# Keys and values of a sparse attention branch from high and low parts, values of two heads in one matmul

**Trace summary.** One profiled execution on the slowest core, in us unless ns is written; L12 is line 12 of the kernel. 1 busy time (PEld: TensorE's weight loads), 2 busy tenths in 40 slices (PEclk: granted clock), 3 DMA queues, 4 the chain that ended last, 5 costly groups with the idle time before them and its releaser, 6 DMA issues. The chain is left out here.

```text
span 2074.0 us, 28557 instructions
## 1 busy us (share of the span) xinstructions
PE 2038.5 (98%) x10769; PEld 1764.4 (85%) x10769; DVE 1635.7 (79%) x3082; ACT 888.6 (43%) x1359; POOL 373.9 (18%) x297
## 2 busy tenths in 40 slices
PE   8999999999999999999999999999999999999998
PEld 6777788888877788789999999999998888888886
DVE  5688567666976445799999999888578888888887
ACT  5466445555234423533444444444334343333334
POOL 2000110000000001000222222222223443444440
PEclk9999999999999999999999999999999999999999
DMA  6512135541321122123788989999999999999993
GB/s 238 174 34 72 51 133 191 189 152 71 111 92 41 61 82 102 64 102 117 261 277 281 345 302 314 344 324 339 361 356 394 368 373 372 377 375 368 369 376 138
DMA packets 137432, 471.40 MB, mean 227 GB/s; under 512 B 10112, under 2 KB 59520, under 8 KB 111568
## 3 DMA queue, kind: packets, MB, share of 16 engines
q1 hardware_dynamic: 50512, 309.33, 41.0%
q0 software_dynamic: 36864, 134.23, 16.6%
q10 hardware_dynamic: 49920, 26.01, 4.3%
HBM read 416.97 MB, written 52.43 MB: 226 GB/s over the span
## 5 line engine op out<-in xcount | busy, mean ns | idle before, releaser
L157 PE MATMUL bank<-xhl,whl 128*128 128x384 f32 (+1 forms) x5256 | 1074.0, 361 | 16.6 <-DVE whl L544 8.6
L157 PEld LDWEIGHTS bank<-xhl,whl 128*128 128x128 f32 x5256 | 936.8, 188 | 103.3 <-issue 12.3
L311 DVE TENSOR_TENSOR whl<-raw,whl 128x1024 fp32r<-128x1024 f32 (+2 forms) x389 | 467.2, 1210 | 202.0 <-ACT whl L304 155.9
L157 PE MATMUL bank<-whl,ag 128*128 128x512 f32 x2304 | 526.4, 390 | 0.9 <-issue 0.8
L157 PEld LDWEIGHTS bank<-whl,ag 128*128 128x128 f32 x2304 | 431.4, 188 | 91.7 <-ACT whl L304 2.5
L304 ACT ACTIVATE whl<-raw 128x1024 fp32r<-128x1024 f32 (+2 forms) x389 | 394.2, 1032 | 83.1 <-PE bank L157 74.9
L2313 POOL DMA_INDIRECT row<-in_U_rows,row_at x128 | 149.2, 1166 | 599.3 <-DVE row L2326 431.6
L2313 POOL DMA_INDIRECT row<-in_V_rows,row_at x128 | 180.2, 1407 | 261.1 <-DVE y_tok L2342 231.8
L2342 DVE SCALAR_TENSOR_TENSOR y_tok<-row,row_a,y_tok 128x1024 f32<-128x1024 f32 x127 | 162.4, 1279 | 2.6
L2326 DVE SCALAR_TENSOR_TENSOR row<-row,h_tok 128x1024 f32<-128x1024 f32 x128 | 155.5, 1216 | 1.2 <-DMA row<-in_U_rows,row_at 1.2
L157 PE MATMUL bank<-yhl,whl 128*128 128x512 f32 x588 | 140.2, 395 | 5.5 <-DVE whl L311 5.1
(11 more groups left out here) (287 smaller groups left out, 1759.5 us busy)
## 6 DMA issues: line engine op xcount, KB each, us to landing
raw<-in_U SPq DMA_DIRECT2D x64, 1024.0 KB, 7.6
raw<-in_V SPq DMA_DIRECT2D x64, 1024.0 KB, 7.0
hidden<-h_both SPq DMA_DIRECT2D x32, 768.0 KB, 10.5
gates<-g_stage ACTq DMA_DIRECT2D x12, 2048.0 KB, 22.2
g_ring<-gates SPq DMA_DIRECT2D x32, 768.0 KB, 10.9
h_ring<-hidden SPq DMA_DIRECT2D x22, 768.0 KB, 8.1
raw<-in_w_ada SPq DMA_DIRECT2D x16, 1024.0 KB, 5.2
raw<-in_w_gla SPq DMA_DIRECT2D x12, 1024.0 KB, 4.9
```

Of the source, the lines that this page charges most:

```text
L157: return e.matmul(o, a, b, start=start, stop=stop, skip_group_check=True)
L311: e.tensor_tensor(lo[:, s], src[:, s], F(hi[:, s]), ALU.subtract).then_inc(dve_lo.of((i, half)))
```

**Timings so far.**

| what | measured |
|---|---|
| median of three runs | 2073.12 us |
| profiled execution, its own time | 2075.72 us |
| its span | 2074.0 us |
| TensorE (PE) busy, whole span | 2038.5 us, 98% |
| VectorE (DVE) busy | 1635.7 us, 79% |
| ScalarE (ACT) busy | 888.6 us, 43% |
| 594 to 712 us, the heads of the sparse branch: PE / DVE / ACT busy | 118.00 / 73.36 / 52.99 us |
| granted TensorE clock in that stretch, share of full speed | 1.00 |

**Computes.**

```python
c_kv = _rmsnorm(kv_raw, kv_norm_g)                       # latents, 256 wide
rel = relu(einsum('bqhd,bsd->bqhs', iqb, ik) * IDX_DIM ** -0.5)
score = where(key_pos <= t, einsum('bqh,bqhs->bqs', iwb * IDX_HEADS ** -0.5, rel), -inf)
_, idx = lax.top_k(score, k_sel)                         # 128 keys of 512
kv_sel = c_kv[idx]
q_lat = einsum('bqhd,hdc->bqhc', qb, w_uk)               # 8 heads of 128
logits = einsum('bqhc,bqkc->bqhk', q_lat, kv_sel) * DSA_HEAD_DIM ** -0.5 - slopes * dist
p = softmax(logits)
o = einsum('bqhc,hcd->bqhd', einsum('bqhk,bqkc->bqhc', p, kv_sel), w_uv)
```

**Modification.** Keys and values are now made from parts too. The weights of two heads are one item of 1024 columns (`w_ukuv`, four items in place of eight tiles) that goes through `raw` and is split like every other. The latents' high parts are copied by ScalarE, and their low parts made by VectorE, between the last gated product of the stage before and the last rounds of the choice; the first item's split stands there as well. Keys are three products per half of the latents; values are made for two heads at once, 256 columns wide, at the first head of each pair, into two banks. The splits of the later items stand in the odd heads, beside those of the query's weights, and the split that stood ahead of head 0's softmax moves into head 1.

```diff
-        + ... + [("w_dq", i, ITEM) for i in range(4)]
+        + [(name, i, n) for i in range(4) for name, n in (("w_dq", ITEM), ("w_ukuv", 1024))]
...
         def scalar_sel(e, q):
...
+            q.wait_ge(pe_sel["ba", 7], dve_sel["ck", 1])
+            for k in range(2):
+                copy(e, CKD(k)[0], ck[:, k * T:(k + 1) * T]).then_inc(act_dsa.of(("ck", k)))
...
         def vector_sel(e, q):
...
+            for k in range(2):
+                hi, lo = CKD(k)
+                q.wait_ge(act_dsa["ck", k])
+                e.tensor_tensor(lo, ck[:, k * T:(k + 1) * T], F(hi), ALU.subtract).then_inc(dve_dsa.of(("ck", k)))
+            split_lo(e, q, IT["w_ukuv", 0])
             for _ in picks:
                 pass
...
+        values.append(loc(1024))
+        keys = [loc(T), loc(T)]
+        CKD = Parts(yhl, 4096, 6)
...
         def tensor_dsa(e, q):
             def head(hd):
...
                 b = dsa_banks.fill(q, ("k", hd))
-                q.wait_ge(in_uk[c][hd])
-                for k in range(2):
-                    m = mul(e, b, uk[:, k * 256:k * 256 + P], ck[:, k * T:(k + 1) * T], k == 0, k == 1)
-                m.then_inc(pe_dsa.of(("k", hd)))
+                project(e, q, b, iu, c, CKD, ck_ready, 2, 512).then_inc(pe_dsa.of(("k", hd)))
                 dsa_banks.give(("k", hd), (act_dsa, ("k", hd)))
-                b = dsa_banks.fill(q, ("v", hd))
-                for n in range(4):
-                    for k in range(2):
-                        m = mul(e, b[:, n * P:(n + 1) * P], ck[:, k * T + n * P:k * T + (n + 1) * P],
-                                uk[:, k * 256 + P:k * 256 + 2 * P], n == 0 and k == 0)
...
+                if c == 1:
+                    spent[iu, 0] = spent[iu, 1] = pe_dsa, ("k", hd)
+                else:
+                    hi, lo = hi_lo(iu)
+                    for half in range(2):
+                        b = dsa_banks.fill(q, ("v", pair, half))
+                        for qt in (2 * half, 2 * half + 1):
+                            for k in range(2):
+                                o = k * 512 + 256
+                                m = mul3(e, b[:, qt % 2 * 256:(qt % 2 + 1) * 256], CKD(k, qt * P, (qt + 1) * P),
+                                         (hi[:, o:o + 256], lo[:, o:o + 256]), qt % 2 == 0 and k == 0)
...
         def scalar_dsa(e, q):
...
+            split_hi(e, q, IT["w_ukuv", 0])
             head(0)
-            split_hi(e, q, IT["w_dq", 1])
...
         def vector_dsa(e, q):
...
-            split_lo(e, q, IT["w_dq", 1])
             for hd in range(H + 1):
...
-                if hd in (1, 3, 7):
-                    split_lo(e, q, (IT["w_dq", 2], IT["w_dq", 3], None, IT["w_zb", 0])[hd // 2])
+                if hd % 2 == 1:
+                    split_lo(e, q, IT["w_dq", hd // 2 + 1] if hd < 7 else IT["w_zb", 0])
+                    if hd < 7:
+                        split_lo(e, q, IT["w_ukuv", hd // 2 + 1])
```

More of the change, by code:

```diff
@@ L56 @@
         + [("w_iq", i, ITEM) for i in range(2)] + [("w_dkv", 0, ITEM)]
-        + [(name, i, ITEM) for i in range(4) for name in ("w_za", "w_ba")] + [("w_dq", i, ITEM) for i in range(4)]
+        + [(name, i, ITEM) for i in range(4) for name in ("w_za", "w_ba")]
+        + [(name, i, n) for i in range(4) for name, n in (("w_dq", ITEM), ("w_ukuv", 1024))]
         + [(name, i, ITEM) for name in ("w_zb", "w_bb", "w_out") for i in range(4)]
@@ L242, in build @@
         in_ada = [sig(f"in_ada{i}", 16) for i in range(3)]
-        in_uk = [sig(f"in_uk{i}", 16) for i in range(2)]
         in_gates = [sig(f"in_gates{i}", 16) for i in range(RING)]
@@ L286, in by_half @@
             name, k, _ = PLAN[i]
-            return name not in ("l0_uq", "l0_ukv", "w_small") and not (name == "w_gla" and k % 3 == 1)
+            return name not in ("l0_uq", "l0_ukv", "w_small", "w_ukuv") and not (name == "w_gla" and k % 3 == 1)
         def load_raw(e, q, i):
@@ L1391, in build @@
         keep2 = loc.at
[L1393 to L1398, removed]
-        def sync_sel(e, q):
[L1401 to L1405, removed]
+        def sync_sel(e, q):
+            load_ahead(e, q, 52, 62)
         def X_late(k):
@@ L1576, in build @@
         dsa_st = [loc(4) for _ in range(8)]
-        qd = Local(L2)(1024)
+        loc2 = Local(L2)
+        qd, values = loc2(1024), [loc2(1024)]
         loc = Local(L, keep + 7176)
-        kv = [loc(1024), loc(1024)]
+        values.append(loc(1024))
+        keys = [loc(T), loc(T)]
+        CKD = Parts(yhl, 4096, 6)
         dsa_scale = 128.0 ** -0.5
         def sync_dsa(e, q):
[L1582 to L1585, removed]
-                if hd in (1, 3, 7):
-                    load_raw(e, q, IT["w_zb", 1 + hd // 2 - hd // 7])
+            load_ahead(e, q, 63, 70)
         def tensor_dsa(e, q):
             def head(hd):
-                c, uk = hd % 2, uks[hd % 2]
-                i = IT["w_dq", hd // 2]
+                c, pair = hd % 2, hd // 2
+                i, iu = IT["w_dq", pair], IT["w_ukuv", pair]
                 b = dsa_banks.fill(q, ("q", hd))
@@ L1597, in head @@
                 b = dsa_banks.fill(q, ("k", hd))
-                q.wait_ge(in_uk[c][hd])
-                for k in range(2):
-                    m = mul(e, b, uk[:, k * 256:k * 256 + P], ck[:, k * T:(k + 1) * T], k == 0, k == 1)
-                m.then_inc(pe_dsa.of(("k", hd)))
+                project(e, q, b, iu, c, CKD, ck_ready, 2, 512).then_inc(pe_dsa.of(("k", hd)))
                 dsa_banks.give(("k", hd), (act_dsa, ("k", hd)))
-                b = dsa_banks.fill(q, ("v", hd))
-                for n in range(4):
-                    for k in range(2):
-                        m = mul(e, b[:, n * P:(n + 1) * P], ck[:, k * T + n * P:k * T + (n + 1) * P],
-                                uk[:, k * 256 + P:k * 256 + 2 * P], n == 0 and k == 0)
-                m.then_inc(pe_dsa.of(("v", hd)))
-                dsa_banks.give(("v", hd), (act_dsa, ("v", hd)))
+                if c == 1:
[9 more added lines that the diff above has]
+                                         (hi[:, o:o + 256], lo[:, o:o + 256]), qt % 2 == 0 and k == 0)
+                        m.then_inc(pe_dsa.of(("v", pair, half)))
+                        dsa_banks.give(("v", pair, half), (act_dsa, ("v", pair, half)))
             def scores(hd):
-                c, k = hd % 2, kv[hd % 2][:, 0:T]
+                c, k = hd % 2, keys[hd % 2]
                 q.wait_ge(act_dsa["q", hd], act_dsa["k", hd])
@@ L1631, in weigh @@
             def weigh(hd):
-                v = kv[hd % 2][:, T:2 * T]
+                v, at = values[hd // 2 % 2], hd % 2 * P
                 b = dsa_banks.fill(q, ("o", hd))
-                q.wait_ge(act_dsa["pt", hd, 2], dve_dsa["pt", hd, 3], act_dsa["v", hd])
+                q.wait_ge(act_dsa["pt", hd, 2], dve_dsa["pt", hd, 3], act_dsa["v", hd // 2, 1])
                 for c in range(4):
-                    m = mul(e, b[:, c * P:T], v[:, c * P:(c + 1) * P], dsa_ptv[:, c, c * P:T], c == 0, c == 3)
+                    m = mul(e, b[:, c * P:T], v[:, c * 256 + at:c * 256 + at + P], dsa_ptv[:, c, c * P:T], c == 0, c == 3)
                 m.then_inc(pe_dsa.of(("o", hd)))
@@ L1659, in tensor_dsa, with ck_ready @@
                     head(hd + 1)
+        def ck_ready(k):
+            return act_dsa["ck", k], dve_dsa["ck", k]
         def yd_ready(k):
@@ L1665, in head @@
             def head(hd):
-                k = kv[hd % 2]
-                c = hd % 2
+                c, pair = hd % 2, hd // 2
                 q.wait_ge(pe_dsa["q", hd])
@@ L1671, in head @@
                 copy(e, qd[:, c * T:(c + 1) * T], dsa_banks.of["q", hd]).then_inc(act_dsa.of(("q", hd)))
[L1672 to L1676, removed]
+                q.wait_ge(pe_dsa["k", hd])
+                copy(e, keys[c], dsa_banks.of["k", hd]).then_inc(act_dsa.of(("k", hd)))
+                if c == 0:
+                    for half in range(2):
+                        q.wait_ge(pe_dsa["v", pair, half])
+                        if pair >= 2:
+                            q.wait_ge(pe_dsa["o", 2 * pair - 3])
+                        copy(e, values[pair % 2][:, half * T:(half + 1) * T], dsa_banks.of["v", pair, half]
+                             ).then_inc(act_dsa.of(("v", pair, half)))
             def flip(hd):
@@ L1705, in scalar_dsa @@
                     flip(hd - 1)
-                if hd in (1, 3, 7):
-                    split_hi(e, q, (IT["w_dq", 2], IT["w_dq", 3], None, IT["w_zb", 0])[hd // 2])
+                if hd % 2 == 1:
+                    split_hi(e, q, IT["w_dq", hd // 2 + 1] if hd < 7 else IT["w_zb", 0])
+                    if hd < 7:
+                        split_hi(e, q, IT["w_ukuv", hd // 2 + 1])
                 if hd < H:
@@ L1790, in sync_mix @@
         def sync_mix(e, q):
-            load_ahead(e, q, 67, 78)
+            load_ahead(e, q, 71, 82)
             e.dma_start(skT[:, :], ins["skT"]).then_inc(in_keys.of("keys"), 16)
@@ L1991, in sync_pq @@
```

(9 more changed lines are left out.)

**Effect.** Change in run time: -0.29%.

The changed kernel takes 2068.64 us, the median of ten runs (2066.70 to 2071.54), against 2073.45 us for the kernel before (median of ten too, 2072.89 to 2077.55): 4.8 us less by medians. The ratio is 0.9971 with a 95% interval of 0.9963 to 0.9979, which is 4.4 to 7.7 us; the two medians alone give 0.9977, inside it. The profiled span fell from 2074.0 to 2065.7 us.

What follows compares the result with a forecast made beforehand. TensorE was taken as the bound in the sparse branch; keys and values of two heads fall from 7.00 to 5.67 us, 1.33 us less, and four pairs give 5.3 us, for 2067.8 us, range 2065.8 to 2071.2.

Steps and rivals of the forecast that it cites:

- The main cause: Sparse branch: TensorE is the bound, busy all of 594 to 712 us, so time taken from its stream should reach the end.
- The sum: Sparse branch heads: keys and values of two heads take 5.67 us instead of 7.00; four pairs give 5.3 us.
- the bound of 0.2%: Whole kernel: chances of 0.75 for faster by over 0.2%, 0.21 for within 0.2%, 0.04 for slower.
- The width of two heads: Values of two heads: 24 matmuls of 256 columns, priced at 2.88 us from the first block's attention.
- What was added on VectorE: Three odd heads: two splits instead of one or none, 2.36 us a split, fit with 1 to 2 us to spare.
- Head 0's softmax: VectorE at the start: loses 3.00 us of idling and a 2.36 us split, so the first softmax step shouldn't come later.
- In front of the last rounds: VectorE at the start: latents' low parts (about 1.2 us) and one split ahead of the last rounds, 3.6 us.

**Why the prediction was right.**

**The main cause.** TensorE sets the pace of the sparse branch's heads (busy for all of 594 to 712 us before and after), and the change shortens its stream. Keys went from 1.71 to 1.36 us a head (eight heads, 2.8 us) and values from 3.57 to 2.88 us a pair (four pairs, 2.8 us). From head 0's query to the last head's transposes TensorE took 117.35 us before and 111.85 us after, 5.50 us less, and the rest of the program, 1369.6 and 1369.5 us, carried that to the end. The kernel went from 2073.45 to 2068.64 us. With the values alone put back to plain 32-bit products the stretch took 114.64 us and the kernel 2070.52; with the keys alone put back, 114.78 and 2070.82 us, against 2074.16 for the kernel before measured beside them. The two halves, 2.8 and 2.9 us of stretch, add up to the whole within 0.2 us.

**The sum.** It was forecast as 5.3 us, by the pace of the query projection for the keys (0.2325 us a matmul, 1.40 us a head) and by the first block's values for the values (2.88 us a pair). The values came to the hundredth. The keys ran at 1.36 us, 0.04 us a head below what was taken, which makes 5.6 us; head 0's keys, at 1.47 us (589.90 to 591.37), take 0.1 back. The forecast time was 2067.8 us, the measured 2068.64, inside the range of 2065.8 to 2071.2. By the ratio the kernel is faster by 0.21 to 0.37%; the forecast amounts to 0.26%, so the bound of 0.2% was passed as narrowly as was expected.

**The width of two heads.** The prediction priced the values from a group of 256 columns and did not say what a narrower one would cost. Made from the same parts one head at a time, they took 5.30 us a pair in place of 2.88, and the kernel 2079.76 us, slower than before. 48 matmuls of 128 columns cost 0.110 us each and 24 of 256 columns 0.120 us: at these widths a matmul has nearly a fixed price. The Trainium skill, page "TensorE: Matmul & The Clock Gate", section "LDWEIGHTS (loading the stationary operand)", gives the time to load a weight tile as its columns divided by 1.2, in nanoseconds: 107 ns for 128 columns by an estimate from that rule. By the pace the trace agrees with it as a floor: 46 weight loads in the 5 us from 681 to 686, 0.109 us each, and the weight load busy for all of them. A single record of such a load lasts 0.192 us there, as the records overlap. At 256 columns the weight load was busy all the time too (2.00 us of 616 to 618 in the changed kernel), so its busy share doesn't tell the two widths apart. Whether the load alone makes the floor, or a narrow matmul of parts also streams more slowly, no run here tells apart.

**What was added on VectorE.** The step was that two splits of weights in an odd head would still fit on VectorE, with 1 to 2 us to spare. They fit, with 2.70 us of idling left. The size was off: the second split was priced at 2.36 us like a full item, but the key and value item is half as wide, and 1.20 us was added (3.56 for both). 3.17 us of idling before, less 1.20, plus 0.74 by which TensorE's keys and values grow in an even head (4.24 us in place of 3.50), gives 2.71. The same slip stands in the price of what precedes the last rounds of the choice of keys, 3.6 us forecast and 2.6 us measured (1.29 for the latents' low parts, 1.29 for the weights'). Neither reached the sum.

**Head 0's softmax.** It was forecast to start no later. It started 10.28 us after head 0's query in place of 13.08, 2.8 us earlier, and that gained nothing: with the query's later splits moved in the kernel before and nothing else, it started 9.37 us after head 0's query, and still the stretch was 117.34 us against 117.35 and the time unchanged.

**In front of the last rounds.** The change has VectorE make the low parts of the latents and of the first key and value weights ahead of the last rounds of the choice of keys. The prediction took that place only as a cost that fits. It is more: with these low parts made behind the rounds TensorE waited 3.08 us for them ahead of head 0's keys, ran the values behind that at a lower clock, and the kernel took 2073.08 us against 2073.51 for the kernel before measured beside it, nothing measurable better. Of the 5.50 us of stretch, 4.65 hang on that place.

**What to carry to other kernels.**

Where TensorE never waits, price a change by the starts of neighbouring groups in a stretch that already runs the new form: that gave 2.88 us for the values and met 2.88. Three products of parts beat one plain 32-bit product here with 512 columns (by 0.35 us a head) and lost with 128 (5.30 us a pair against 3.57). With 256 columns they beat the plain products of 128 that stood there, by 0.69 us a pair; so join heads until the matmul is wide before going to parts. Plain products joined to 256 columns were not run. Plain records took 0.112 us with 128 columns and 0.428 with 512, so an estimate for 256 is 0.22 us a record, or 3.5 us for the 16 records of a pair: joining without parts would bring little. New operands must be ready when TensorE arrives: put their making ahead of long work on the same engine that isn't needed until later.

**What the runs showed of the hardware.**

A wait of TensorE cost more than its length. With the low parts made behind the rounds, and behind 3.08 us of idling, the granted clock in the profiled execution stood at 0.80 from 594 to 596 us, 0.50 for 596 to 598, 0.69 to 599 and then 1.00, and the 24 matmuls of head 0's values that met it took 4.27 us in place of 2.87, so 1.4 us came on top. The two levels are 2.4 and 1.2 GHz, as the Trainium skill's page "TensorE: Matmul & The Clock Gate" has them in its section "What's actually happening"; the trace agrees, with 1.00 and 0.50.

Executions of the same code differ by how long such a fall lasts. At about 276 us, behind 0.75 us of idling and a run of one-column matmuls, the granted clock fell to 0.50 in the profiled execution of the kernel before and in that of the changed one. It was back at 1.00 by 286 us in the first and by 280 in the second; from 281 to 300 us it was 0.87 and 1.00 on average, with 73 and 90 matmuls in the window, and head 0 started 2.66 us apart. A change of 5 us is then read from its own stretch, or from the median of many runs, and not from two spans.
